# Down-projection weights in slabs of 512 rows, loaded by one transfer each

## What was changed

The rows of a down slab are dealt out four to a partition instead of twice two, so a slab is one transfer of 2 MB with runs of 16,384 bytes and one semaphore. Only the last two down slabs are still loaded in two halves, by columns of the buffer, the second half with a semaphore of its own. To match the new order of the rows, VectorE writes the activations in four groups of 64 columns instead of two of 128, and TensorE turns them with eight products (two for each group, one onto each half of the partitions) instead of two transposes of 128 x 128. ScalarE's copy then reads PSUM in order.

```diff
@@ -142,12 +142,12 @@
             s //= 2
         return w[0, 4 * P * s:4 * P * (s + 1), col:col + N].rearrange("(k p) n -> p k n", p=P)
 
-    def expert_slab_source(e, s, half=0):
+    def expert_slab_source(e, s):
 
         if s < UNIT_SLABS:
             return w_gate_up[0, bass.ds(e, 1), 2 * P * s:2 * P * (s + 1), :].rearrange("a (p k) n -> p (a k n)", k=2)
-        at = 2 * P * (2 * (s - UNIT_SLABS) + half)
-        return w_down[0, bass.ds(e, 1), at:at + 2 * P, :].rearrange("a (p k) n -> p (a k n)", k=2)
+        at = 4 * P * (s - UNIT_SLABS)
+        return w_down[0, bass.ds(e, 1), at:at + 4 * P, :].rearrange("a (p k) n -> p (a k n)", k=4)
 
     with ExitStack() as ctx:
         def sb(name, shape, dt=F32):
@@ -224,7 +224,7 @@
 
 
         slot_in = [sem(f"slot_in{i}") for i in range(SLOTS)]
-        second_in = [sem(f"second_in{i}") for i in range(SLOTS)]
+        last_in = [sem(f"last_in{i}") for i in range(2)]
         raw_in = [sem(f"raw_in{q}") for q in range(RAW)]
         x_in = [sem(f"x_in{t}") for t in range(NT)]
         x_again = sem("x_again")
@@ -336,7 +336,7 @@
         sig_ready = sem("sig_ready")
         glu_ready = sem("glu_ready")
         act_ready = sem("act_ready")
-        at_out = sem("at_out")
+        at_out = [sem(f"at_out{b}") for b in range(2)]
         act_turned = sem("act_turned")
         d_hi = sem("d_hi")
         d_lo = sem("d_lo")
@@ -406,13 +406,6 @@
             if extra:
                 return i * (16 * TURNED) + 16 * (len(range(at, EXPERTS * SLABS, SLOTS)) - EXPERTS + j + 1)
             return 16 * (((i * TURNED + j) * SLABS + s) // SLOTS + 1)
-
-        def halves_of(i, j, s, extra):
-
-            at = slot_of(i, j, s, extra)
-            end = EXPERTS * SLABS if extra else (i * TURNED + j) * SLABS + s + 1
-            pieces = sum(m % SLABS >= UNIT_SLABS for m in range(at, end, SLOTS))
-            return i * (16 * TURNED) + 16 * (pieces - EXPERTS + j + 1) if extra else 16 * pieces
 
         def done_through(i, j, s):
 
@@ -477,11 +470,13 @@
                     else:
                         for b in range(2):
                             sp.wait_ge(tile_done[b], done_through(i, j - 1, s) if extra else e * SLABS + s - SLOTS + 1)
-                    if s < UNIT_SLABS:
-                        sp.dma_start(in_rows[at], expert_slab_source(e, s)).then_inc(slot_in[at], 16)
+                    rows = expert_slab_source(e, s)
+                    if not extra and e * SLABS + s >= EXPERTS * SLABS - 2:
+                        for half in range(2):
+                            at_half = slice(2 * D * half, 2 * D * (half + 1))
+                            sp.dma_start(in_rows[at][:, at_half], rows[:, at_half]).then_inc((slot_in[at], last_in[s % 2])[half], 16)
                     else:
-                        sp.dma_start(in_rows[at][:, 0:2 * D], expert_slab_source(e, s)).then_inc(slot_in[at], 16)
-                        sp.dma_start(in_rows[at][:, 2 * D:], expert_slab_source(e, s, 1)).then_inc(second_in[at], 16)
+                        sp.dma_start(in_rows[at], rows).then_inc(slot_in[at], 16)
 
             for e in range(EXPERTS):
                 expert(*divmod(e, TURNED), e, False)
@@ -993,8 +988,8 @@
                     at = slot_of(i, j, s, shift)
                     if half == 0:
                         pe.wait_ge(slot_in[at], loads_of(i, j, s, shift))
-                    elif s >= UNIT_SLABS:
-                        pe.wait_ge(second_in[at], halves_of(i, j, s, shift))
+                    elif not shift and (i * TURNED + j) * SLABS + s >= EXPERTS * SLABS - 2:
+                        pe.wait_ge(last_in[s % 2], 16)
                     return in_rows[at][:, 2 * D * half:2 * D * (half + 1)]
 
                 def opening(u):
@@ -1029,9 +1024,12 @@
 
                 def turn_act(u):
                     pe.wait_ge(act_ready, i * (2 * TURNED) + (2 * j + u + 1))
-                    for kk in range(2):
-                        mm = pe.transpose(pa[:, T * u + P * kk:T * u + P * (kk + 1)], actv[:, u, P * kk:P * (kk + 1)], ident[:, :])
-                    mm.then_inc(at_out, 1)
+                    for k in range(4):
+                        for at in (slice(0, ROWS), slice(ROWS, P)):
+                            mm = pe.matmul(pa[at, T * u + ROWS * k:T * u + ROWS * (k + 1)], actv[:, u, ROWS * k:ROWS * (k + 1)],
+                                           ident[:, at], start=True, stop=True)
+                            if k == 3:
+                                mm.then_inc(at_out[at.start // ROWS], 1)
 
                 def turn_one_hot():
 
@@ -1392,9 +1390,9 @@
                     act.activation(p_rt[:, j % 2, :], pb[:, 0:T], ACT.Copy).then_inc(prt_ready, 1)
 
                 def turned_act(u):
-                    act.wait_ge(at_out, i * (2 * TURNED) + (2 * j + u + 1))
-                    act.activation(actT[:, 4 * u:4 * u + 4, :].rearrange("p (h m) r -> p h m r", h=2),
-                                   pa[:, T * u:T * (u + 1)].rearrange("p (m h r) -> p h m r", m=2, h=2),
+                    for b in range(2):
+                        act.wait_ge(at_out[b], i * (2 * TURNED) + (2 * j + u + 1))
+                    act.activation(actT[:, 4 * u:4 * u + 4, :], pa[:, T * u:T * (u + 1)].rearrange("p (k r) -> p k r", k=4),
                                    ACT.Copy).then_inc(act_turned, 1)
 
                 def gathered(q):
@@ -1861,8 +1859,8 @@
                     dve.wait_ge(sig_ready, i * (2 * TURNED) + (2 * j + u + 1))
                     dve.tensor_tensor(sig[:, u, :], gm[:, u, :], sig[:, u, :], ALU.mult).then_inc(glu_ready, 1)
                     dve.wait_ge(glu_ready, i * (2 * TURNED) + (2 * j + u + 1))
-                    apart = [a[:, u, :].rearrange("p (c k) -> p k c", k=2) for a in (uc, sig)]
-                    dve.scalar_tensor_tensor(actv[:, u, :].rearrange("p (k c) -> p k c", k=2), apart[0], 1.0, apart[1],
+                    apart = [a[:, u, :].rearrange("p (c k) -> p k c", k=4) for a in (uc, sig)]
+                    dve.scalar_tensor_tensor(actv[:, u, :].rearrange("p (k c) -> p k c", k=4), apart[0], 1.0, apart[1],
                                              ALU.add, ALU.mult).then_inc(act_ready, 1)
 
                 def gate_rows():
```

## The program it belongs to

```python
gu = jnp.matmul(xblk, w_gate_up[e]) + b_gate_up[e]          # 1024 -> 2048
g = jnp.minimum(gu[:, 0::2], SWIGLU_LIMIT)
u = jnp.clip(gu[:, 1::2], -SWIGLU_LIMIT, SWIGLU_LIMIT)
act = (u + 1.0) * (g * jax.nn.sigmoid(SWIGLU_ALPHA * g))     # 1024 wide
return jnp.matmul(act, w_down[e]) + b_down[e]                # 1024 -> 1024
```

## The kernel as it stood

| | us |
|---|---|
| time, median of 3 runs | 1392.41 (1390.74 to 1392.5) |
| the profiled execution, its own time | 1390.98 |
| its span in the profile | 1389.2 |
| TensorE busy (92% of the span) | 1275.0 |
| VectorE busy (33%) | 455.8 |
| ScalarE busy (25%) | 350.7 |

### One profiled run, no edit

How to read it: one execution, slowest core, us unless ns; L and a number is a source line. 1 busy time by engine, 2 the same in 40 slices (tenths; PEclk the granted TensorE clock), 3 DMA queues, 4 the chain that set the end, 5 groups by cost and what they waited for, 6 DMA issues and landing times.

```text
span 1389.2 us, 15978 instructions
## 1 busy us (share of the span) xinstructions
PE 1275.0 (92%) x6697; PEld 661.4 (48%) x6697; DVE 455.8 (33%) x832; ACT 350.7 (25%) x588; POOL 48.4 (3%) x74
## 2 busy tenths in 40 slices
PE   5999999999998999999988888988888988889996
PEld 4877799888877333333333333333333333333332
DVE  4757757677766212111211112111112111112111
ACT  4655476546543111111110111110111110111110
POOL 3000000022120000000000000000000000000000
PEclk9999999999999999999999999999999999999999
DMA  8454345443389799999999999999999999999995
GB/s 258 146 181 133 103 160 182 154 150 130 119 285 380 281 428 425 425 422 425 429 423 427 425 423 426 426 427 425 424 425 426 426 425 426 424 424 426 426 426 246
DMA packets 69022, 470.28 MB, mean 339 GB/s; under 512 B 5524, under 2 KB 5600, under 8 KB 36176
## 3 DMA queue, kind: packets, MB, share of 16 engines
q1 hardware_dynamic: 67152, 464.02, 82.0%
q0 software_dynamic: 1792, 5.18, 1.4%
HBM read 468.12 MB, written 1.05 MB: 338 GB/s over the span
## 4 chain that ended last, share of the span: by engine, by line
PE 51%; DMA 41%; DVE 5%; ACT 1%; issue 1%; DVEq 0%; SPq 0%; ACTq 0%
PE pu L614 16%; PE pt L1012 12%; DMA raw<-in_w_gate_up 10%; DMA freed<-in_w_gate_up 10%; DMA gates_rows<-in_w_gate_up 10%; DMA work<-in_w_gate_up 10%; PE pb L1025 8%; PE pu L652 5%; PE pa L1033 1%; PE pu L982 1%; PE pt L830 1%; PE pa L842 1%; DVE w_lo L1456 1%; PE pt L678 1%; PE pb L943 1%
## 5 line engine op out<-in xcount | busy, mean ns | idle before, releaser
L1012 PE MATMUL pt<-freed,xeT 128*64 128x512 f32 x768 | 176.0, 598 | 22.1 <-DMA freed<-in_w_gate_up 21.3
L614 PE MATMUL pu<-w_hi,part_a 128*128 128x512 f32 x512 | 168.2, 401 | 7.3 <-DVE w_lo L1456 5.4
L1456 DVE TENSOR_TENSOR w_lo<-raw,w_hi 128x2048 fp32r<-128x2048 f32 x56 | 128.7, 2317 | 48.3 <-ACT w_hi L1133 48.3
L1012 PE MATMUL pt<-raw,xeT 128*64 128x512 f32 x512 | 118.2, 599 | 15.3 <-DMA raw<-in_w_gate_up 14.8
L1856 DVE TENSOR_SCALAR gm<-pt 128x256 f32<-128x256 f32 x64 | 27.2, 424 | 290.4 <-PE pt L1012 287.4
L1874 DVE SCALAR_TENSOR_TENSOR d_parts<-pb,g_row,d_parts 128x512 fp32r<-128x512 f32 x32 | 24.0, 751 | 269.7 <-ACT d_parts L1411 269.7
L614 PEld LDWEIGHTS pu<-w_hi,part_a 128*128 128x128 f32 x512 | 97.1, 190 | 31.2 <-issue 9.2
L1133 ACT ACTIVATE w_hi<-raw 128x2048 fp32r<-128x2048 f32 x56 | 105.6, 1906 | 23.3 <-PE pu L614 20.8
L1012 PEld LDWEIGHTS pt<-freed,xeT 128*64 128x64 f32 x768 | 50.7, 136 | 127.2 <-issue 82.6
L614 PE MATMUL pu<-w_lo,part_a 128*128 128x512 f32 x256 | 100.5, 393 | 0.0
L1025 PE MATMUL pb<-freed,actT 128*64 128x512 f32 x384 | 89.5, 600 | 0.1
(11 more groups left out here) (296 smaller groups left out, 1573.5 us busy)
## 6 DMA issues: line engine op xcount, KB each, us to landing
freed<-in_w_gate_up SPq DMA_DIRECT2D x48, 2048.0 KB, 34.7
raw<-in_w_gate_up SPq DMA_DIRECT2D x32, 2048.0 KB, 34.3
freed<-in_w_down SPq DMA_DIRECT2D x48, 1024.0 KB, 33.1
raw<-in_w_in SPq DMA_DIRECT2D x40, 1024.0 KB, 5.2
beyond_rows<-in_w_gate_up SPq DMA_DIRECT2D x16, 2048.0 KB, 33.6
gates_rows<-in_w_gate_up SPq DMA_DIRECT2D x16, 2048.0 KB, 34.9
work<-in_w_gate_up SPq DMA_DIRECT2D x16, 2048.0 KB, 35.0
raw<-in_w_down SPq DMA_DIRECT2D x32, 1024.0 KB, 33.4
```

What stands on the lines that cost most here:

```text
L614: last_mm = pe.matmul(dst, stat_parts[a], move_parts[b], start=first and q == 0, stop=last and q == 2)
L1012: mm = pe.matmul(pt[ROWS * b:ROWS * (b + 1), u, :], xe[:, s, :], rows[:, at:at + N], start=False, stop=s == KD - 1, skip_group_check=True)
L1456: dve.tensor_tensor(w_lo[:, g % RING, :, :], raw[:, g % RAW, :, :], w_hi[:, g % RING, :, :], ALU.subtract).then_inc(lo_ready, 1)
```

## Measured

Run time stayed within half a per cent, down by 0.3%.

| | before | changed |
|---|---|---|
| median of 14 runs each, us | 1392.18 (1390.74 to 1393.23) | 1388.24 (1385.0 to 1389.9) |
| ratio, 95% interval | | 0.997 (0.9962 to 0.9978) |
| the profiled execution, its own time, us | 1390.98 | 1389.13 |
| its span, us | 1389.2 | 1387.3 |

The changed kernel is 3.9 us faster, 0.3%. By the interval the gain is 3.1 to 5.3 us.

The account below looks back on a forecast made before the run. The weight stream was taken to bound the kernel from about 520 us to the end. The terms summed as 1392.4 - 1.5 + 1.2 = 1392.1, shaded to 1391.5 us for fewer packets and signals; range 1385.5 to 1396.5.

Parts of the forecast that it names:

- the stream bounds the kernel: From about 520 us to the end, the weight stream keeps the DMA engines fully taken at 425 GB/s; TensorE has slack.
- the later start on a down slab: TensorE starting a down slab only when all of it is there starves nothing, since about seven slabs are queued.
- Longer runs are not faster by themselves: Weight stream: the stretch with mostly long packets moves at 424 GB/s, the one with mostly short ones at 432.
- the saving of 1.5 us: Mixed-packet stretches, about a third of the time, rise from 419 and 422 to 424 GB/s: 2.3 us, counted as 1.5.
- The strongest way to a slower kernel: Long packets really move at 424 GB/s against 432, costing 5.5 us; with 1.2 us more, 1399.1 us; slower had 0.24.
- The fewer signals: Two of an expert's eight completion signals go; fewer packets and signals only relieve the queues, so 1392.1 is shaded to 1391.5.
- The price of the new turning: Two turns of activations become eight small products each, estimated at 0.65 us: 0.6 us more at the end, again in first expert.

## Afterwards

### Why the prediction was right in its range and wrong in its main term

The forecast was 1391.5 us, most likely no change beyond 0.2%, in a range of 1385.5 to 1396.5. The kernel takes 1388.24 us, 0.3% less: within the range, but on the faster side, which had been given 0.31.

**The main cause of the gain is the fixed price of a packet on a weight stream that fills the DMA engines: fewer packets save 4.1 us.** A packet is one unbroken run of bytes that one DMA engine moves. The change makes one packet of 16,384 bytes out of two of 8,192 in 60 of 64 down slabs, 16 packets fewer on each of the 16 DMA engines for an expert. Two short packets take 626 ns in the records, one long one 614. The stream rises from 340.22 to 341.83 MB in 800 us, an expert's 12.583 MB shrink from 29.588 to 29.448 us, and over the 874 us between 490 us (when the stream is full) and the last gate_up landing at 1364 us, 29.7 experts, that is 4.1 us. With the rows dealt out as before but still one transfer and one signal, the stream fell back to 340.26 MB and the kernel took 1394.28 us; with runs of 4,096 bytes it took 1401.75 us and each additional packet cost 9.2 ns. A packet is also one run of addresses in memory, and no run here tells whether the price is paid in the DMA engine or at the memory.

**That the stream bounds the kernel held.** TensorE needs 26.82 us for an expert when nothing is late (486.20 to 513.02 us in the chain of waits; before: 26.42, from 484.66 to 511.08), less than the stream's 29.45, so the additional 0.40 us per expert disappears in the middle, and so does the later start on a down slab.

**"Longer runs are not faster by themselves" is the step that failed, and with it the saving of 1.5 us that the forecast gave the stream.** It compared stretches of 10 us, 424 GB/s where long packets prevailed and 432 where short ones did, and took the difference for an effect of size, with the sign turned round. The DMA share that stands below each of those counts gives it away (before, 1168 to 1178 us with mostly long packets, then 1188 to 1198 us with mostly short ones; packets, MB, share):

```profile
q1 hardware_dynamic: 291, 4.23, 99.6%
...
q1 hardware_dynamic: 480, 4.32, 102.9%
```

A stretch that is credited with 102.9% of the engines' time has been given packets that belong to its neighbours. Divided by the share, 432 becomes 420 and 424 becomes 425, close to the 419.9 and 426.3 GB/s that steps of 1 us with only short and only long packets average over 600 to 1300 us. The two mixed stretches, 419 GB/s at a share of 99.1% and 422 at 100.0%, become 423 and 422 and fall between. The saving of 1.5 us was drawn from those mixed stretches, as if mixing were what slows the stream, and no run bears that out; the term was 4.1 us.

**The strongest way to a slower kernel,** 1399.1 us with long packets moving at 424 where short ones had 432, falls with the same step.

**The fewer signals were a right guess of little weight.** A signal has a median of 9 ns in the records, two for each engine and expert; with one transfer and one signal for a down slab and the short packets kept, the stream did not move (340.26 for 340.22 MB).

**The price of the new turning was about right in sum.** Foreseen were 0.6 us at the end and as much in the first expert. At the end it was 0.39 us: a turn of 0.69 us for 0.44 (0.65 was estimated) and a second of 0.47 for 0.37, as well as 0.18 us on VectorE that had not been foreseen, less 0.15 us in the down products. In the first expert TensorE reaches the first slab of the following expert 33.9 us after its first product instead of 33.4, 0.5 us more (from the profile in which the clock stayed up there; in the other, with a granted clock of 0.91 from 460 to 480 us, it took 35.4 us). The old loads with only the new turning took 1393.02 us beside 1391.52, 0.4 to 2.9 us more by the interval.

The sum of the measured terms is -4.1 + 0.4 + 0.5 = -3.2 us. The two measurements of the change are -3.9 us (interval -5.3 to -3.1) and, in a second set of runs, -2.9 us (1388.63 beside 1391.52; -4.6 to -1.8 by the ratio); the sum lies in both intervals.

The Trainium skill, page "DMA: Bandwidth & Descriptors", section "Where 436 GB/s comes from", puts the ceiling of the 16 DMA engines' way into SBUF at 435.2 GB/s. The trace agrees: the medians of 614 and 313 ns are 301 ns apart for 8,192 bytes, 27.2 GB/s for an engine and 435 for sixteen. What is left over is 12 ns in each packet, an estimate from medians in whole ns. The stream shows only 8.7 to 9.2 ns of it; the records of neighbouring packets overlap slightly (their shares add up to 100.3 to 101.0%), which goes that way, but the difference has not been settled.

### What to carry to other kernels

Where a stream holds all DMA engines for their whole time, count packets as well as bytes: here each additional one cost 9 ns of its engine's time, and halving the packets of a third of the bytes gave 0.47% of rate. Read such a rate over hundreds of microseconds or from single packets, and divide a short stretch by its own DMA share before comparing it with another. Work that was added to an engine with slack cost only where the path is bare, at the first and the last expert, and that is where to price it. A load that has to be cut is better cut along its bytes than along its partitions: two transfers over all 128 partitions cost the stream nothing that showed, two over 64 partitions each cost the kernel a third more time.

### What the runs showed of the hardware that was not expected

**A load into 64 partitions runs at half rate.** With each down slab cut into a transfer for partitions 0 to 63 and one for 64 to 127, stretches moved 228 to 231 GB/s, with the DMA engines fully taken, and others 428 to 431, and a half of 1 MB took 4.1 to 5.0 us to land after the load before it, as long as a slab of 2 MB over 128 partitions; the kernel took 1875.89 us. The Trainium skill, page "SBUF — State Buffer", section "Door 1: The DMA port swizzle", has partitions 0 to 63 on eight of the sixteen ports and 64 to 127 on the other eight, so that either half can use only half of them. The trace agrees, with packets of a median of 1,179 ns in a slow stretch for 613 in a quick one.

**VectorE slows down when it reads every fourth float.** The product that puts the activations together, 128 x 256 in float32, took a median of 425 ns with every second element read and 612 ns with every fourth, for the same 256 elements. Before, then changed:

```profile
L1865 DVE SCALAR_TENSOR_TENSOR actv<-uc,sig x64: 424/425/426, 475.6 to 1372.5; 128x256 f32<-128x256 f32 x64
```

```profile
L1863 DVE SCALAR_TENSOR_TENSOR actv<-uc,sig x64: 605/612/629, 475.2 to 1370.1; 128x256 f32<-128x256 f32 x64
```

With the elements read one after the other, in the kernel with runs of 4,096 bytes, it took 425 ns as well, so a step of two costs nothing and a step of four does; a step of three was not run.

**The start of the experts moves by itself.** In the profiles the first expert began between 451.2 and 457.7 us; in the latest of them the granted clock had dropped to 0.72 and 0.83 in two stretches of the mixers. Single profiles of two kernels a few microseconds apart are therefore compared from that point on, not from zero.
